# A fused two-block model on one core: a causal mask moved from TensorE to VectorE, a product moved from GpSimd to VectorE, an earlier first block, and new ordering tables

## The chip, the core and the metric

The kernel runs on 1 core of one Trainium2 chip. The metric is device time in microseconds (us) of one launch. Before the change it is 1875.64 us, the median of 3 runs (1875.45 to 1875.77). TensorE multiplies, VectorE and ScalarE do elementwise work, GpSimd does little here, SyncE issues the weight DMAs.

## The reference, cut to what matters

256 positions, width 1024, everything float32, 8 stages in a row:

```python
for l in range(2):
    x = x + 0.5 * swiglu(rms_norm(x), w_gate, w_up, w_down)      # "ffn"
    u = rms_norm(x) @ w_in                                        # "mix": scan, attention, convolution
    y_ssd = y_fwd + y_bwd + xs * d_skip                           # the skip: xs times one number per head
    x = x + concat([y_ssd * silu(z), y_mla, y_conv]) @ w_out
    x = x + 0.5 * swiglu(rms_norm(x), w_gate, w_up, w_down)      # "ffn"
for l in range(2):                                                # "hyb"
    sc = einsum('bhqrd,bhkrd->bhrqk', q, k) * scale               # 8 heads, 2 score maps each
    p = softmax(where(causal, sc, -inf))
    a = p[:, :, 0] - lam * p[:, :, 1]
    x = x + (sigmoid(ga) * (attention(a, v) @ w_a) + sigmoid(gb) * (mlstm @ w_b)) @ w_o
```

## The kernel before, in words

All weights are streamed once, as 601 blocks of (mostly) 128 x 1024 floats, through a ring of 8 buffers `RAW`. Each block is split in two rounded halves so that TensorE can work in its fast format: ScalarE copies `RAW` to `WH` (phase `split`), VectorE subtracts, `WL = RAW - WH`. The activations have the same two halves (`XTH`, `XTL`; `FR` and `HTB` for later inputs). A block is then 12 matmuls of 512 columns (2 rows of weights, 2 halves of the positions, 3 products), or 24 of 256 columns where the output is transposed. A split is made up to 5 blocks ahead of its matmuls.

Everything else (attention heads, scans, convolutions, norms) is cut in small phases, set between the blocks. One Python class, `Order`, writes the one list of phases that all engines follow, each taking its own part of it in that order. It keeps an account of when each engine would be free, from a table of lengths (`WORK`, in nanoseconds / 10, by engine: P, A, V, G), of the lead that each kind of phase gets (`LEAD`) and three numbers per kind of stage (`RULE`). So a change of a number moves phases on all engines at once; an engine never passes over a phase whose input is late.

Names that the prediction uses:

- Start: `flip x` transposes a pair of column blocks of x on TensorE (`bank<-CONSTS,X`), ScalarE makes `XTH` of it, VectorE `XTL`. `xsq` is the sum of squares on ScalarE (`JUNK`). SyncE's loads stand in `SP.program`.
- Mixer attention: `sc` (scores, `bank<-QTK,QTQ`; VectorE's row maximum, `STATS<-bank`, and its negative times the scale, `STATS<-STATS`; ScalarE's exponential, `MP`), `pt` (transposes, `bank<-CONSTS,MP`; ScalarE's copy `MPT`), `pv` (times values, `bank<-MV,MPT`), `mo_a` (VectorE's division, `MO`).
- Mixer scan: `xs` transposes the inputs, `skip` is `XK = XS * D` (GpSimd before), `mid` adds it, `state`, `fin`, `seg`, `apply` are the scan's products.
- Last layers' attention, per head h: `as` (scores: 8 small matmuls from `QT`, for two maps r, and two mask matmuls `bank<-ROUNDED`; VectorE's maxima; ScalarE's 4 exponentials into `PA`), `ap` (VectorE combines both maps into `PC`), `at` (3 transposes `bank<-CONSTS,PC`, ScalarE's copy `PT`), `av` (times values `bank<-VA,PT`, ScalarE's copy `QH`). Head h+2 starts when `at` of head h is placed.

In `as` the mask is part of the sum in PSUM: an identity times a table of 0 and -1e30 is added to the diagonal squares of the scores. VectorE then takes maxima of three squares of 128 columns by one reduction, joins two of them, and multiplies.

Of the kernel before, what the change touches and what calls it, by code (L numbers as in the profile page):

```python
# [54 lines left out]
def constants():  # L55
# [77 lines left out]
class Dry:  # L133
# [15 lines left out]
    tensor_copy = tensor_reduce = reciprocal = memset = tensor_tensor_scan = dma_start = op  # L149


class Lin:


    def __init__(self, key, name, l, ks, step, c0, w, kind, src, pairs=None, after=()):
# [33 lines left out]
}  # L189

TABLE = {
# [41 lines left out]
class Order:  # L233
# [5 lines left out]
    def __init__(self, stages):  # L239
# [15 lines left out]
        for c in (4, 6):  # L255
            self.add("flip", "x", 0, c, 2)
# [2554 lines left out]
```

## Time and profile before

| | value |
|---|---|
| median of runs | 1875.64 us |
| the profiled execution: time | 1878.07 us |
| the profiled execution: span | 1876.3 us |
| TensorE busy | 1857.9 us, 99% |
| VectorE busy | 1219.0 us, 65% |
| ScalarE busy | 1070.4 us, 57% |
| GpSimd busy | 115.6 us, 6% |
| read from HBM | 307 MB, 164 GB/s |

The span is cut into stages as follows: ffn to about 200 us, mixer to 440, two ffn to 795, mixer to 1030, ffn to 1200, first last-layer to 1540, second to the end. A matmul's busy time overlaps that of the next (512 columns are busy for 0.39 us and follow each other every 0.23 us), so a busy TensorE can still hold small losses; waits show as idle time before an instruction, in square brackets, with what ended them.

### The profile page before, as it was taken

The numbers are of one execution on the slowest core, as the hardware profiler recorded it, in microseconds if no ns is written. First come the engines' busy times: TensorE is split into PE (matmuls) and PEld (weight loads), VectorE is DVE, ScalarE is ACT, GpSimd is POOL, SyncE is SP. The second block draws the span as 40 slices with busy tenths as digits, with TensorE's granted clock in tenths as the row PEclk, the third lists the DMA queues.
The fourth block names the chain that finished last, engine by engine and source line by source line (L and its number), as shares of the span: only waits on it lengthen the run. The fifth ranks groups of instructions, "written<-read, shape, count | busy, mean of one in ns | idle before, by whom it ended". The sixth has DMA issues, their size and how long they took to land.

```text
span 1876.3 us, 25102 instructions
## 1 busy us (share of the span) xinstructions
PE 1857.9 (99%) x9898; PEld 1577.6 (84%) x9898; DVE 1219.0 (65%) x1798; ACT 1070.4 (57%) x1585; POOL 115.6 (6%) x91
## 2 busy tenths in 40 slices
PE   9999999999999999999999999999999999999999
PEld 7888998788888888899788888888888788888877
DVE  5655696775555555588776555597666568775755
ACT  5444676755444444476766444465776456667642
POOL 0000111100000000011200000002000000210000
PEclk9999999999999999999999999999999999999999
DMA  7555553245555555554325546554345545534553
GB/s 279 187 180 185 168 165 112 86 140 184 181 186 190 184 180 185 185 175 135 100 93 170 188 151 219 170 182 153 128 149 186 177 161 180 168 125 142 183 180 112
DMA packets 88886, 309.86 MB, mean 165 GB/s; under 512 B 9904, under 2 KB 10544, under 8 KB 88768
## 3 DMA queue, kind: packets, MB, share of 16 engines
q1 hardware_dynamic: 87984, 306.35, 49.7%
q8 instruction: 78, 1.28, 0.3%
q0 software_dynamic: 496, 1.65, 0.2%
q14 instruction: 40, 0.33, 0.1%
q10 hardware_dynamic: 288, 0.25, 0.0%
HBM read 307.16 MB, written 1.05 MB: 164 GB/s over the span
## 4 chain that ended last, share of the span: by engine, by line
PE 96%; DVE 1%; ACT 1%; DMA 1%; issue 0%; SPq 0%; POOL 0%; ACTq 0%; DVEq 0%
PE bank L1096 92%; PE bank L1093 4%; DMA RAW<-in_WALL_dram 1%; DVE WL L1942 0%; ACT WH L1496 0%; DVE XC L2091 0%; DVE MO L2261 0%; ACT MPT L1496 0%; ACT JUNK L1496 0%; DVE STATS L2252 0%; ACT MP L1496 0%; DVE X L2028 0%; ACT XS L1496 0%; SPq L2724 0%; DVE XDD L2298 0%
## 5 line engine op out<-in xcount | busy, mean ns | idle before, releaser
L1942 DVE TENSOR_TENSOR WL<-RAW,WH 128x1024 fp32r<-128x1024 f32 (+3 forms) x601 | 710.1, 1190 | 460.4 <-ACT WH L1496 456.7
L1496 ACT ACTIVATE WH<-RAW 128x1024 fp32r<-128x1024 f32 (+2 forms) x603 | 614.2, 1027 | 493.1 <-PE bank L1096 480.3
L1096 PE MATMUL bank<-WH,XTH 128*128 128x512 f32 (+2 forms) x1440 | 556.8, 387 | 0.7 <-DVE WL L1942 0.7
L1096 PE MATMUL bank<-WL,XTH 128*128 128x512 f32 (+2 forms) x1440 | 547.6, 380 | 0.0
L1096 PE MATMUL bank<-WH,XTL 128*128 128x512 f32 (+2 forms) x1440 | 547.1, 380 | 0.0
L1096 PE MATMUL bank<-WH,FR 128*128 128x512 f32 x1136 | 352.0, 392 | 0.0
L1096 PEld LDWEIGHTS bank<-WL,XTH 128*128 128x128 f32 x1440 | 271.0, 188 | 51.3
L1096 PEld LDWEIGHTS bank<-WH,XTH 128*128 128x128 f32 x1440 | 271.4, 188 | 50.6 <-issue 1.4
L1096 PEld LDWEIGHTS bank<-WH,XTL 128*128 128x128 f32 x1440 | 271.4, 188 | 49.6 <-issue 1.4
L1096 PEld LDWEIGHTS bank<-WH,FR 128*128 128x128 f32 x1136 | 210.3, 188 | 42.4
L1096 PE MATMUL bank<-WL,FR 128*128 128x512 f32 x568 | 222.2, 391 | 0.0
L1096 PE MATMUL bank<-XTH,WH 128*128 128x256 f32 (+1 forms) x528 | 151.4, 287 | 0.0
L1096 PE MATMUL bank<-XTH,WL 128*128 128x256 f32 (+1 forms) x528 | 149.5, 283 | 0.0
L1096 PE MATMUL bank<-XTL,WH 128*128 128x256 f32 (+1 forms) x528 | 149.5, 283 | 0.0
L1096 PEld LDWEIGHTS bank<-WL,FR 128*128 128x128 f32 x568 | 106.8, 188 | 23.7
L1096 PEld LDWEIGHTS bank<-XTL,WH 128*128 128x128 f32 (+1 forms) x528 | 99.6, 189 | 0.6
L1096 PEld LDWEIGHTS bank<-XTH,WH 128*128 128x128 f32 (+1 forms) x528 | 99.6, 189 | 0.6
L1096 PEld LDWEIGHTS bank<-XTH,WL 128*128 128x128 f32 (+1 forms) x528 | 99.5, 188 | 0.4
L2641 POOL TENSOR_TENSOR STATS<-STATS,HALFS 128x1 f32<-128x1 f32 (+2 forms) x36 | 65.5, 1831 | 482.8 <-DVE STATS L2582 168.9
L1096 PE MATMUL bank<-WH,HTB 128*128 128x512 f32 x256 | 80.8, 397 | 3.1 <-DVE WL L1942 3.1
L1496 ACT ACT_TABLE_LOAD x51 | 65.4, 1283 | 4.3 <-PE bank L1096 1.9
L1096 PEld LDWEIGHTS bank<-WH,HTB 128*128 128x128 f32 x256 | 47.9, 188 | 14.7 <-DVE WL L1942 3.5
(316 smaller groups left out, 1676.5 us busy)
## 6 DMA issues: line engine op xcount, KB each, us to landing
RAW<-in_WALL_dram SPq DMA_DIRECT2D x553, 512.0 KB, 3.3
RAW<-in_WALL_dram SPq DMA_DIRECT2D x40, 256.0 KB, 2.6
RAW<-in_WALL_dram SPq DMA_DIRECT2D x8, 448.0 KB, 3.4
X<-in_x_dram SPq DMA_DIRECT2D x4, 256.0 KB, 4.9
out_dram<-X SPq DMA_DIRECT2D x4, 256.0 KB, 2.0
ROWP<-in_ROWP_dram POOLq DMA_DIRECT2D x1, 672.0 KB, 10.3
CONSTS<-in_CST_dram POOLq DMA_DIRECT2D x1, 664.0 KB, 7.9
ROUNDED<-in_CSTR_dram POOLq DMA_DIRECT2D x1, 208.0 KB, 11.7
```

The lines of the kernel that those rows point to most:

```text
L1093: return self.e.transpose(out, in_, self.k.EYE[0:rows, 0:rows])
L1096: return self.e.matmul(out, lhs, rhs, start=start, stop=stop, skip_group_check=True)
L1496: return self.e.activation(out, in_, func, **k)
L1942: self.e.tensor_tensor(lo, raw, hi.bitcast(F32), ALU.subtract).then_inc(*self.up("lo", j))
L2641: self.e.tensor_tensor(st, st, k.HM[:, 0:n], ALU.pow).then_inc(*self.up("rsqrt_pool", key))
```

## The change

1. `as`: the two mask matmuls of a head are gone. VectorE takes, per map r and per block of 128 queries t, one `tensor_tensor_reduce`: it adds the mask (a table in SBUF, `MK`) to the scores in PSUM, writes the sum to `PA` in SBUF and takes the maximum. ScalarE's exponential reads `PA` in place of PSUM. The PSUM bank comes free after VectorE, not after ScalarE.
2. `skip`: the product moves from GpSimd to VectorE, as two phases, and starts after `state_x` of both chunks.
3. Start: the first block's matmuls stand ahead of the last two transposes of x, and the second weight block's DMA ahead of the second half of x. `xsq` stands later.
4. `WORK`, `LEAD`, `RULE` and the rule for when banks come free have other numbers; phases move throughout.

```diff
-    mk = np.concatenate([le, np.ones((128, 128), np.float32), le], 1) / np.float32(8)
+    mk = np.concatenate([np.zeros((128, 128), np.float32), neg, neg], 1)
...
-    "as": "P147 V143 A202", "ap": "V125", "at": "P34 A50", "av": "P68 A40",
+    "as": "P102 V126 A175", "ap": "V137", "at": "P37 A45", "av": "P68 A40",
...
-RULE = {"ffn": (400, 30, 60), "mix": (440, 100, 60), "hyb": (420, 30, 0)}
+RULE = {"ffn": (260, 120, 20), "mix": (440, 340, 60), "hyb": (340, 100, 20)}
...
+    def late_x(self):
+
+        for c in (4, 6):
+            self.add("flip", "x", 0, c, 2)
+            self.add("split", c // 2)
+        self.add("xsq", 0, 0)
+        self.add("split", 4)
+        self.add("xsq", 0, 1)
+        self.add("rstd", 0)
...
         self.ends["block", j] = self.at["P"] + HOP["P"]
+        if j == 0:
+            self.late_x()
...
         def skip():
-            yield [("skip", i, t) for t in range(2)]
+            yield "state_x", i, 0
+            for t in range(2):
+                yield [("skip", i, t)]
...
         for c0, c1, q0, k1 in ((0, 128, 0, 128), (128, 384, 128, 256)):
             for r in range(2):
                 rr = slice(64 * r, 64 * r + 64)
-                self.mm(ps[r][:, c0:c1], k.QT2[rr, h, q0:q0 + 128], k.QT2[rr, 8 + h, 0:k1], c0 == 0, False)
-        for r in range(2):
-            self.mm(ps[r][:, :].rearrange("p (a s) -> p a s", a=2)[:, :, 0:128], k.EYER, k.CUT[:, 1:2, :].to_broadcast([128, 2, 128]),
-                    False, True).then_inc(*self.up("as_pe", (i, h, r)))
+                m = self.mm(ps[r][:, c0:c1], k.QT2[rr, h, q0:q0 + 128], k.QT2[rr, 8 + h, 0:k1], c0 == 0, c0 > 0)
+                if c0:
+                    m.then_inc(*self.up("as_pe", (i, h, r)))
...
-            e.tensor_reduce(mx[:, 3 * r:3 * r + 3], k.PS[k.bank["as", i, h, r]][:, 0:384].rearrange("p (r k) -> p r k", r=3), AX.X,
-                            ALU.max).then_inc(*self.up("as_dve"))
-        w.wait_ge(*self.now("as_dve"))
-        e.tensor_tensor(m3[:, :, 1], m3[:, :, 1], m3[:, :, 2], ALU.max).then_inc(*self.up("as_dve"))
+            for t, c0, c1 in ((0, 0, 128), (1, 128, 384)):
+                m = e.tensor_tensor_reduce(k.PA[:, h % 2, r, c0:c1], k.PS[k.bank["as", i, h, r]][:, c0:c1],
+                                           k.MK[:, 128 - 128 * t:256], 1.0, -3e38, ALU.add, ALU.max,
+                                           accum_out=mx[:, 2 * r + t:2 * r + t + 1])
+            m.then_inc(*self.up("as_dve", (i, h, r)))
...
             if n == 0:
-                first = k.io["WALL"][0:128 * BLK].rearrange("(p n) -> p n", p=128)
+                first, second = (k.io["WALL"][128 * BLK * j:128 * BLK * (j + 1)].rearrange("(p n) -> p n", p=128) for j in range(2))
                 e.dma_start(k.RAW[:, 0, 0:512], first[:, 0:512]).then_inc(*k.sig.landed("raw_first", 0))
                 e.dma_start(k.RAW[:, 0, 512:1024], first[:, 512:1024]).then_inc(*k.sig.landed("raw0", 0))
+                e.dma_start(k.RAW[:, 1, :], second).then_inc(*k.sig.landed("raw1", 1))
```

How instructions stand at three places, before and now (line numbers differ between the two kernels: 1093 and 1106 are transposes, 1096 and 1109 matmuls, 1496 and 1507 ScalarE's operations, 1942 and 1951 the subtraction).

SyncE at the start of the program, before (each row is one or more DMAs; `X` is the input, `RAW` a weight block):

```order
1 L2724 DMA X<-in_x_dram 128x512 x2
2 L2728 DMA RAW<-in_WALL_dram 128x512
3 L2729 DMA RAW<-in_WALL_dram 128x512
4 L2724 DMA X<-in_x_dram 128x512 x2
5 L2736 DMA RAW<-in_WALL_dram 128x1024 x39
```

and now:

```order
1 L2734 DMA X<-in_x_dram 128x512 x2
2 L2738 DMA RAW<-in_WALL_dram 128x512
3 L2739 DMA RAW<-in_WALL_dram 128x512
4 L2740 DMA RAW<-in_WALL_dram 128x1024
5 L2734 DMA X<-in_x_dram 128x512 x2
6 L2747 DMA RAW<-in_WALL_dram 128x1024 x38
```

The second weight block stands ahead of the second half of x. On TensorE the first block's 12 matmuls stand after the first 8 transposes of x instead of after all 16.

VectorE in the first mixer, the second half of its attention heads, before (`STATS<-bank` is a row maximum, two to each pair of heads; `MO` is `mo_a`, `WL` a split; `XK` does not stand on this engine):

```order
166 L2261 TENSOR_TENSOR MO<-bank,STATS 128x2x256
167 L1942 TENSOR_TENSOR WL<-RAW,WH 128x1024
168 L2249 TENSOR_REDUCE STATS<-bank 128x2
169 L2252 SCALAR_TENSOR_TENSOR STATS<-STATS 128x2
170 L2249 TENSOR_REDUCE STATS<-bank 128x2
171 L2252 SCALAR_TENSOR_TENSOR STATS<-STATS 128x2
172 L2249 TENSOR_REDUCE STATS<-bank 128x2
173 L2252 SCALAR_TENSOR_TENSOR STATS<-STATS 128x2
174 L2249 TENSOR_REDUCE STATS<-bank 128x2
175 L2252 SCALAR_TENSOR_TENSOR STATS<-STATS 128x2
176 L1942 TENSOR_TENSOR WL<-RAW,WH 128x1024 x2
```

and now, from the same heads, and further down where `skip` (`XK`) has come to stand:

```order
156 L2258 TENSOR_REDUCE STATS<-bank 128x2
157 L2261 SCALAR_TENSOR_TENSOR STATS<-STATS 128x2
158 L2267 RECIPROCAL STATS<-STATS 128x2x4
159 L2270 TENSOR_TENSOR MO<-bank,STATS 128x2x256
160 L2082 TENSOR_TENSOR PR<-bank,CHC 128x2x256 x2
161 L1951 TENSOR_TENSOR WL<-RAW,WH 128x1024 x2
162 L2258 TENSOR_REDUCE STATS<-bank 128x2
...
195 L2338 TENSOR_TENSOR XK<-XS,ROWP 128x1024
196 L1951 TENSOR_TENSOR WL<-RAW,WH 128x1024
197 L2315 TENSOR_TENSOR YT<-bank,EX 128x512 x2
198 L2338 TENSOR_TENSOR XK<-XS,ROWP 128x1024
```

The first maximum of the later heads (head 5) now stands ahead of `MO` and of two splits, not behind them. On TensorE two blocks of 24 matmuls (the last of `pr`, the first of `yc`) now stand between the scores of head 5 and those of head 4, and the transposes of head 5 come behind both.

ScalarE in the first of the last layers, around the exponentials of head 6 (`PA`; `BO` is an eviction that needs another function table, `PT` and `QH` are the copies of `at` and `av`), before:

```order
543 L1496 ACTIVATE BO<-bank,SUMS 128x512 x2
544 L1496 ACTIVATE PT_108<-bank 128x384 x2
545 L1496 ACT_TABLE_LOAD
546 L1496 ACTIVATE PA,STATS<-bank,STATS 128x128
547 L1496 ACTIVATE PA,STATS<-bank,STATS 128x256
548 L1496 ACTIVATE PA,STATS<-bank,STATS 128x128
549 L1496 ACTIVATE PA,STATS<-bank,STATS 128x256
550 L1496 ACTIVATE QH<-bank 128x2x128 x2
551 L1496 ACTIVATE WH<-RAW 128x1024 x2
```

and now:

```order
537 L1507 ACTIVATE WH<-RAW 128x1024
538 L1507 ACTIVATE PT_108<-bank 128x384
539 L1507 ACTIVATE PA,STATS<-PA,STATS 128x128
540 L1507 ACTIVATE PA,STATS<-PA,STATS 128x256
541 L1507 ACTIVATE PA,STATS<-PA,STATS 128x128
542 L1507 ACTIVATE PA,STATS<-PA,STATS 128x256
543 L1507 ACTIVATE QH<-bank 128x2x128
544 L1507 ACTIVATE PT_108<-bank 128x384
545 L1507 ACTIVATE PA,STATS<-PA,STATS 128x128
```

The eviction `BO` with its table loads has moved behind the heads; the copy `PT` of head 5 now stands behind the exponentials of head 6. On TensorE, between the scores of head 6 and the second product of head 5 (`av 5`), there stood one block of 12 matmuls before, and there stands one now; between the scores of head 6 and `at 6` there stood two blocks, and there stands one, with `as 7` beside it.

## Rows read from the trace of the kernel before

**Rows 1.** The page: engines' busy time.

```profile
PE 1857.9 (99%) x9898; PEld 1577.6 (84%) x9898; DVE 1219.0 (65%) x1798; ACT 1070.4 (57%) x1585; POOL 115.6 (6%) x91
```

**Rows 2.** Waits of TensorE: waited for: us in total, times, longest us.

```profile
PE bank L1096 <- DVE WL L1942: 3.8, 3, 1.6
PE bank L1093 <- ACT MP L1496: 3.7, 2, 1.8
PE bank L1093 <- DMA X<-in_x_dram: 2.3, 2, 2.1
PE bank L1096 <- DVE MO L2261: 0.9, 2, 0.5
PE bank L1096 <- ACT MPT L1496: 0.5, 2, 0.2
```

**Rows 3.** Timeline of the start: start, us, engine, what [idle before <-releaser].

```profile
7.52 0.68 DVE L1937 TENSOR_TENSOR WL<-RAW,WH 128x512 fp32r<-128x512 f32 x1
9.49 1.06 PE L1093 MATMUL bank<-CONSTS,X 128*128 128x128 f32 x8 [2.11 <-DMA X<-in_x_dram]
10.31 0.48 PE L1096 MATMUL bank<-WH,XTH 128*128 128x512 f32 x1
10.65 1.06 ACT L1496 ACTIVATE WH<-RAW 128x1024 fp32r<-128x1024 f32 x1 [1.27 <-DMA RAW<-in_WALL_dram]
19.43 0.50 PE L1096 MATMUL bank<-WH,XTH 128*128 128x512 f32 x1 [0.67 <-DVE WL L1942]
```

**Rows 4.** Timeline of the first mixer, 308 to 315 us.

```profile
308.15 4.75 POOL L2688 TENSOR_TENSOR XK<-XS,ROWP 128x1024 f32<-128x1024 f32 x2 [54.45 <-PE bank L1093]
308.34 2.79 DVE L1942 TENSOR_TENSOR WL<-RAW,WH 128x1024 fp32r<-128x1024 f32 x1
311.06 0.68 DVE L2249 TENSOR_REDUCE STATS<-bank 128x2 f32<-128x512 f32 x1
311.77 1.14 DVE L2252 SCALAR_TENSOR_TENSOR STATS<-STATS 128x2 f32<-128x2 f32 x1
314.30 0.63 PE L1093 MATMUL bank<-CONSTS,MP 128*128 128x128 f32 x4 [1.84 <-ACT MP L1496]
```

**Rows 5.** A group of VectorE by line and shape: busy us, mean ns of one | idle before.

```profile
L1942 DVE TENSOR_TENSOR WL<-RAW,WH 128x1024 fp32r<-128x1024 f32 x553 | 674.8, 1229 | 415.8 <-ACT WH L1496 412.4
```

**Rows 6.** Busy time of a stretch behind rows 4: PE, PEld, DVE, ACT, POOL, PEclk, DMA, GB/s.

```profile
315.00:319.00 4.00, 4.00 (x14) 3.29 (x13) 1.04 (x3) 2.42 (x8) 0.00 (x0) 0.57 0.06 23
```

**Rows 7.** TensorE's timeline, heads 0 and 1 of a last layer.

```profile
1327.43 0.93 PE L1096 MATMUL bank<-QT 64*128 64x128 f32 x8
1328.29 0.51 PE L1096 MATMUL bank<-ROUNDED 128*128 128x256 f32 x2
1329.92 0.39 PE L1096 MATMUL bank<-WH,XTH 128*128 128x512 f32 x1
1335.39 0.86 PE L1093 MATMUL bank<-CONSTS,PC 128*128 128x128 f32 x6
```

**Rows 8.** VectorE's and ScalarE's timelines, the same heads.

```profile
1328.78 1.02 DVE L2540 TENSOR_REDUCE STATS<-bank 128x3 f32<-128x384 f32 x2
1330.23 0.46 ACT L1496 ACTIVATE PA<-bank,STATS 128x128 f32<-128x128 f32 x1 [3.85 <-DVE STATS L2546]
1334.06 0.22 ACT L1496 ACTIVATION_READ_ACCUMULATOR PA<-bank,STATS 128x1 f32 x1
1334.84 0.75 DVE L2565 SCALAR_TENSOR_TENSOR PC<-PA,STATS 128x128 f32<-128x128 f32 x2
```

**Rows 9.** Groups of VectorE that bound the new operation.

```profile
L2177 DVE TENSOR_TENSOR CW<-CW,bank 128x256 f32<-128x256 f32 x8 | 3.0, 414 | 0.0
L2565 DVE SCALAR_TENSOR_TENSOR PC<-PA,STATS 128x256 f32<-128x256 f32 x16 | 7.7, 480 | 0.0
L2172 DVE RECIPROCAL RS<-RS 128x256 f32<-128x256 f32 x2 | 3.5, 1752 | 2.5 <-ACT RS L1496 2.5
```

**Rows 10.** TensorE's timeline, `at 6` of the same layer.

```profile
1379.98 0.49 PE L1093 MATMUL bank<-CONSTS,PC 128*128 128x128 f32 x3
```

More of the change, by code:

```diff
@@ L148 @@
     matmul = transpose = activation = tensor_tensor = tensor_scalar = scalar_tensor_tensor = op
-    tensor_copy = tensor_reduce = reciprocal = memset = tensor_tensor_scan = dma_start = op
+    tensor_copy = tensor_reduce = tensor_tensor_reduce = reciprocal = memset = tensor_tensor_scan = dma_start = op
 class Lin:
@@ L201 @@
 TAKES.update({"as": 2, "msc": 2})
-HOP = {"P": 20, "A": 6, "V": 6, "G": 10}
+FREES = {"seg": "A", "as": "V"}
+HOP = {"P": 20, "A": 6, "V": 6, "G": 35}
 LEAD = {
-    "ffn": {},
-    "mix": {"qk": 300, "mla_head": 60, "rope1": 300, "decay": -50, "states": 60, "segment": 30, "finish": 100, "flips": 30, "conv": 60, "conv2": 100, "evicted": 60},
-    "hyb": {"hq": -200, "diff_head": 150, "sums": -100, "chain": 200, "hb_t": 30, "u": -200, "rows": -50, "hb": 200, "pair": 200, "hconv": -200, "bz": 30, "evicted": -50},
+    "ffn": {
+        "sums": -140, "flips": -80, "evicted": 30, "steps": -100,
+    },
+    "mix": {
+        "qk": 200, "mla_head": 60, "rope1": -70, "decay": -50, "states": 100, "segment": 50, "finish": 100, "flips": 80,
+        "conv": 60, "conv2": 100, "evicted": 60, "sums": 100, "skip": 60, "heads": 150,
+    },
+    "hyb": {
+        "hq": -350, "diff_head": 280, "sums": 40, "chain": -10, "hb_t": -140, "u": 60, "rows": 60, "hb": 380, "pair": 80,
+        "hconv": -50, "bz": -100, "evicted": -130, "flips": -50, "steps": -50, "oan": 100,
+    },
 }
-RULE = {"ffn": (400, 30, 60), "mix": (440, 100, 60), "hyb": (420, 30, 0)}
+RULE = {"ffn": (260, 120, 20), "mix": (440, 340, 60), "hyb": (340, 100, 20)}
 def plain(phase):
@@ L289, in add @@
             since = self.at[step[0]] + HOP[step[0]]
-            if step[0] == "A":
-                first = first or since
+            if step[0] == FREES.get(name):
+                first = since
         for b in self.next_small(name):
-            self.empty[b] = first if name == "seg" else since
+            self.empty[b] = first or since
         self.taken += TAKES.get(name, 0)
@@ L299, in add @@
         return since
+    def late_x(self):
[6 more added lines that the diff above has]
+        self.add("rstd", 0)
+        self.go(self.steps([("evict", ("up", 0, 1)), [("setup2",)], *([("rope", x)] for x in range(5))]))
     def next_small(self, name):
@@ L1440, in as_ @@
         k, w = self.k, self.w
-        ps = [self.tbank(("as", i, h, r), "as_act", (i, h, r))[1] for r in range(2)]
+        ps = [self.tbank(("as", i, h, r), "as_dve", (i, h, r))[1] for r in range(2)]
         for j in range(2):
             w.wait_ge(*self.at("qkf_act", (i, j, h // 2 * 2)))
-        w.wait_ge(*self.at("const5", 0))
         for c0, c1, q0, k1 in ((0, 128, 0, 128), (128, 384, 128, 256)):
@@ L1904, in program @@
             "mo_a": self.mo_a, "mo_var": self.mo_var, "mo_y": self.mo_y, "cum": self.cum,
-            "state_x": self.state_x, "fin": self.fin, "seg": self.seg, "mid": self.mid, "fin_y": self.fin_y,
+            "state_x": self.state_x, "fin": self.fin, "seg": self.seg, "skip": self.skip, "mid": self.mid, "fin_y": self.fin_y,
             "fin_var": self.fin_var, "ift": self.ift, "chain": self.chain, "lam": self.lam, "rope2": self.rope2,
@@ L2321, in seg, with skip @@
             *self.up("et_dve", (i, n)))
+    def skip(self, i, t):
+        k, w, e = self.k, self.w, self.e
+        h16 = lambda a: a.rearrange("p (h x) -> p h x", h=16)
+        for c in (0, 4):
+            w.wait_ge(*self.at("xs_act", (i, t, c)))
+        w.wait_ge(*self.at("xs_pe", (i, 1, 4)))
+        e.tensor_tensor(h16(k.XK[:, t, :]), h16(k.XS[:, t, :]),
+                        k.row("ssd_d", k.layer(i), 16).unsqueeze(2).to_broadcast([128, 16, 64]), ALU.mult).then_inc(
+            *self.up("skip_dve", (i, t)))
     def mid(self, i, t):
         k, w, e = self.k, self.w, self.e
-        w.wait_ge(*self.at("skip_pool", (i, t)))
+        w.wait_ge(*self.at("skip_dve", (i, t)))
         w.wait_ge(*self.at("fin_dve", (i, t, 1, 0)))
@@ L2680, in mo_var @@
         self.rsqrt(("mo", i, t), 8)
-    def skip(self, i, t):
-        k, w = self.k, self.w
-        h16 = lambda a: a.rearrange("p (h x) -> p h x", h=16)
-        for c in (0, 4):
-            w.wait_ge(*self.at("xs_act", (i, t, c)))
-        w.wait_ge(*self.at("xs_pe", (i, 1, 4)))
-        self.e.tensor_tensor(h16(k.XK[:, t, :]), h16(k.XS[:, t, :]),
-                             k.row("ssd_d", k.layer(i), 16).unsqueeze(2).to_broadcast([128, 16, 64]), ALU.mult).then_inc(
-            *self.up("skip_pool", (i, t)))
     def fin_var(self, i, t, g):
```

25 lines of the change are left out of this document (7 added, 18 removed), and 42 rows, old and new, of the table WORK.

## The prediction

> **What bounds the kernel now.** The page first: TensorE is busy 99% of the span, VectorE 65% [rows 1]. Its work is one chain of matmuls, so only three things can move the time: fewer matmuls, fewer waits of TensorE, or new waits. The waits of TensorE come next [rows 2]: the five largest sum to 11.2 us, and each place is found in the timeline by its bracket. Between two matmuls of 512 columns that stand 0.23 us apart and are busy 0.39 us, the first 0.16 us of a wait are hidden, so a wait costs that much more than its row says. Neither VectorE nor ScalarE is the bound of the whole; they matter where TensorE reaches a phase before they have made its input.
>
> **Start.** Before, TensorE makes all 16 transposes of x before its first weight matmul. The last 8 wait 2.11 us for the second half of x (begin 9.49) and the first block begins at 10.31, though its low half was ready at 7.52 + 0.68 = 8.20 [rows 3]. Now it begins at about 8.3. 12 matmuls of 0.227 us last 2.7: 11.0. Then 8 transposes, 10.31 - 9.49 = 0.8: 11.9, if x is there. x and the second weight block have changed places in SyncE's row; they landed by 9.49 and 10.65 [rows 3], so now roughly the reverse, both before 11.0. Blocks 2, 3, 4 then begin at 11.9, 14.6 and 17.3; the fourth began at 19.43 before. Between, ScalarE has two pairs of `XTH` (0.8 each) and two splits (1.06) to do from 11.5, to 15.2, VectorE's `WL` follows by 16.9, so the fourth is not late; the squares, which held it back before, stand behind it. That would be 2.1 us; I take off 0.3 for waits at block 3, whose low half is ready at about the same time as TensorE: -1.8. Ends: -0.5 (x arrives late) and -2.1.
>
> **Mixers.** In each, TensorE waits 1.84 us for an exponential (`MP`) at head 5 [rows 4]; both waits make the 3.7 of [rows 2]. Why was it late? VectorE's subtraction at 308.34 takes 2.79 us, and the small product at 311.77 takes 1.14. The same subtraction takes 1.229 on the mean of 553 [rows 5]. Just there GpSimd works on `XK`, 308.15 to 312.90 [rows 4]. So GpSimd's skip costs VectorE 1.56 us on the first and about 1.0 on the second, 2.5 us on the path to `MP`, more than the wait. The change takes the skip off GpSimd, and moves the place: two blocks now stand between the scores and the transposes of head 5, and its maximum stands ahead of two subtractions. Both alone would be enough. The waits for `MO` (0.9) and `MPT` (0.5) [rows 2] are of the same stretch; the heads are now through before `state` and `fin`, so `MO` is early. 3.7 + 0.9 + 0.5 = 5.1, and 6 x 0.16 hidden, is 6.1. The skip on VectorE costs it 2 x 1.229 = 2.5 us in a mixer, which is what the contention took: VectorE's load is unchanged, and the two products stand beside blocks on which nothing waits for 5 us. New order, new small waits: I give back 0.5. Sum -5.6. Ends: -6.5 and -2.0 (as many waits come back as new).
>
> The Trainium skill (SBUF — State Buffer, "Who interferes with whom") says that a VectorE instruction with two SBUF inputs contends with a GpSimd instruction that reads SBUF, and that one with at most one SBUF input does not. The trace agrees: the reduction from PSUM at 311.06, inside GpSimd's span, takes its usual 0.68 us [rows 4].
>
> **Last layers: the masks.** Two heads of scores take 1329.92 - 1327.43 = 2.49 us, the part without masks 1328.29 - 1327.43 = 0.86 each [rows 7]. 2.49 - 2 x 0.86 = 0.77 a pair, 3.1 a layer, 6.2 in both.
>
> **Last layers: what VectorE pays.** No row has `tensor_tensor_reduce` from PSUM and SBUF. A `TENSOR_TENSOR` of 256 columns with a PSUM input takes 0.414, a `SCALAR_TENSOR_TENSOR` of 256 takes 0.480 [rows 9]; from 256 to 1024 columns the plain form grows from 0.414 to 1.229 [rows 5, 9], 1.06 ns a column, so 128 columns fewer are 0.13 us less. Per head two of 128 and two of 256, each with a read of its maximum. Low end 2 x (0.28 + 0.41) + 4 x 0.05 = 1.6; high end 2 x (0.35 + 0.48) + 4 x 0.2 (ScalarE's own read of an accumulator is 0.22 [rows 8]) = 2.5. I take the product form and short reads: 1.9. Before, VectorE's part was 1330.23 - 1328.78 = 1.45 with the two small operations [rows 8]; now 1.9 + 0.2 = 2.1, so 0.65 us more a head.
>
> The Trainium skill (VectorE: DVE Perf Modes, "Two Vector instructions with no wait between them") counts an operation that also writes its accumulator as two instructions. That speaks for the high end, 2.5, by which each of the two waits below is 0.6 to 1.2 us longer.
>
> **Where TensorE then waits.** (a) Heads 0 and 1, order unchanged: `PC` of head 1 ended at 1334.84 + 0.75 = 1335.59 [rows 8], and `at 1` began 0.36 after 1335.39 [rows 7], 0.16 us of room. Now `PC` comes 0.65 later, 1336.24, and TensorE 0.77 earlier, 1334.98: a wait of 1.25 us. (b) Head 6. Count from the start of `as 4`: scores 0.95, VectorE 2.1, eight exponentials 1334.28 - 1330.23 = 4.05 [rows 8], `PC` of head 5 1.3 later (1335.59 - 1334.28): 8.4. A subtraction, 1.23; head 6 on VectorE 2.1; its exponentials 2.05: 13.8; then `QH` and the `PT` of head 5, 0.85 on ScalarE: 14.6, for which `av 5` waits. TensorE: two heads 1.7, two blocks 5.5, `at 4`, `as 6`, `av 4`, `at 5` 2.4, a block 2.7, `as 7` 0.9: 13.2. Wait 1.4 us, where `at 6` had none [rows 10]. A layer: -3.1 + 1.25 + 1.4 = -0.45; both -0.9. Ends: -6.2 (VectorE and ScalarE in time) and +2.6 (high end: waits 1.85 and 2.6). Taking the `BO` eviction with its table load out from between these heads is already in the count.
>
> The ffn stages differ by one block's place each: 0.
>
> **Sum.** -1.8 - 5.6 - 0.9 = -8.3. The profiled execution took 1878.07, 1.8 beyond its span of 1876.3. In it the granted clock fell right after the wait of rows 4, 315 to 319 at 0.57 on the mean [rows 6], half speed for some 3.4 us: (1 - 0.57) x 4 = 1.7 us, and the second mixer has the same wait without it. So 1878.07 - 1.7 - 8.3 = 1868.1 by the profile, and 1875.64 - 8.3 = 1867.3 by the median, whose 2.4 us less than the profiled time this fall mostly explains. I take 1867.3.
>
> **Rivals.**
> A, the heads are in time: the new waits (a) and (b) don't come, since the exponentials are shorter from SBUF, or VectorE's part is near 1.6 and runs beside the second map's scores. Masks bring all 6.2: -13.6, 1862.0. For: VectorE has 35% idle. Against: (a) had 0.16 us of room.
> B, the mixers give back what they gain: the denser attention stretch (sc, pt, pv of heads 4 to 7 now have one or two blocks less between them) waits anew for `MPT` and exponentials, 2 us a mixer. -1.8 - 1.6 - 0.9 = -4.3, 1871.3. A piece of it is contention that moves: GpSimd keeps the convolution's product, and a subtraction and `XDD` now stand beside it on VectorE; at the price of rows 4 they lose 2.5 us a mixer, covered by the 5.5 us of two blocks ahead of `state`. By the skill's rule named above this loss comes for sure; whether it reaches TensorE is the cover's matter.
> C, slower: the new operation runs far below the plain ones. VectorE's slowest row is `RECIPROCAL`, 1.752 us for 256 columns [rows 9]; at that rate a head costs 5.3 us. Each us beyond 1.9 costs about 4 us a layer, one at (a) twice and one at (b) twice or more. Slower by 0.2% needs waits of 8.7 us a layer instead of 2.65, a head at 3.4 us; at 5.3 the kernel is near 1895.
> D, the change adds up to nothing: the start's gain is lost to x arriving late, mixers as B, head cost near 2.7: 1875.
>
> **How the numbers follow.** Forecast 0.50 (1864.5 to 1870.5), A 0.20, B 0.18, D 0.08, C 0.04. The range reaches to A and past B: 1862.0 to 1873.0, which leaves D, C and the far side of A out. 0.2% of the median is 3.75 us, about what can be told from no change: faster is below 1871.9, slower above 1879.4. Faster: forecast, A and most of B, 0.84; same 0.12; slower 0.04.
>
> **What would show it.** Start: first weight matmul at 8.3, fourth block near 17.5, no wait for `WL` there. Mixers: no `MP` wait of 1.8, subtractions near 1.23 while no GpSimd product of 1024 columns runs. Last layers: VectorE's 8 new instructions in 1.9 us a head; waits before `at 1` and before `av 5` of each layer, for `PC` and `PT`, 1.25 and 1.4 us. I am wrong if these waits are absent or over 3 us, if the mixers show new waits of more than 1 us each, or if the first block doesn't begin before 9.

## The result, and the profile after

The kernel after takes 1872.58 us (median of 20 runs, 1872.08 to 1873.28). The kernel before took 1876.09 us in the 20 runs beside it (1875.45 to 1877.80); its three runs shown earlier had 1875.64. The ratio is 0.9981, with a 95% interval of 0.9975 to 0.9987: 3.5 us faster, where 8.3 were forecast. By the bound of the prediction, 0.2%, this is just no change. The time lies inside the stated range (1862.0 to 1873.0), but at its far end and outside the forecast's own part of it (1864.5 to 1870.5). The profiled execution of after took 1872.58 us, its span is 1870.4.

The same events, in the two profiled executions, show by stage where the time went. Each row is the beginning of one set of transposes on TensorE:

| event | before, us | after, us | shift | what lies since the row above |
|---|---|---|---|---|
| second half of x behind the first ffn | 201.09 | 199.03 | -2.06 | start and first ffn |
| the same behind the first mixer | 421.79 | 418.07 | -3.72 | first mixer: -1.66 |
| behind the two ffn stages | 796.61 | 792.80 | -3.81 | -0.09 |
| behind the second mixer | 1015.66 | 1011.84 | -3.82 | second mixer: -0.01 |
| gate values of the first last layer | 1216.80 | 1212.87 | -3.92 | -0.10 |
| `GA` of the first last layer | 1506.77 | 1501.81 | -4.97 | its attention: -1.05 |
| `GA` of the second last layer | 1843.51 | 1837.63 | -5.88 | -0.91 |

The two mixers are the same work in the same order, and the second gave nothing: 219.05 us before, from one second half of x to the next, and 219.04 after. The first lasted 220.69 before and 219.04 after. The 1.66 us of the first are the fall of the clock [rows 6] (1.7 us by the prediction's own working), which this execution of before has and after has not. So the mixers, from which 5.6 us were expected, gave 0.

The waits of TensorE in after (waited for: us in total, times, longest us), to be read beside [rows 2]:

```profile
PE bank L1109 <- issue: 3.3, 2, 1.7
PE bank L1109 <- DVE WL L1951: 3.1, 2, 1.6
PE bank L1109 <- DVE FR L1964: 3.0, 2, 1.5
PE bank L1106 <- DVE PC L2585: 2.0, 2, 1.0
PE bank L1109 <- DVE BLANK L1925: 1.2, 1, 1.2
PE bank L1109 <- ACT PT L1507: 1.1, 2, 0.6
PE bank L1106 <- ACT IFT L1507: 0.9, 2, 0.5
PE bank L1106 <- ACT QTK L1507: 0.7, 2, 0.3
PE bank L1109 <- DVE WL L1946: 0.9, 1, 0.9
```

`MP`, `MO` and `MPT` are gone, as forecast. In their place stand two rows of 3.3 and 3.0 us, each two times: once in each mixer. The timeline of TensorE shows the places (start, us, engine, what, and in brackets the idle time before). The first is behind the last transposes of the latents, the second behind the last transposes of ys:

```profile
222.14 0.71 PE L1106 MATMUL bank<-CONSTS,MP 128*128 128x128 f32 x5
224.51 0.70 PE L1109 MATMUL bank<-WH,FR 128*128 128x512 f32 x2 [1.67 <-issue]
...
398.10 1.03 PE L1106 MATMUL bank<-CONSTS,XS 128*128 128x128 f32 x8
400.63 0.71 PE L1109 MATMUL bank<-WH,FR 128*128 128x512 f32 x2 [1.50 <-DVE FR L1964]
```

VectorE's timeline says what both wait for, the rounding and remainder (`FR`) of what was just transposed, 223.54 to 224.81 and 399.61 to 401.27; the matmuls start before the last of them is made. For the first place, whose row names no releaser, this is read off the times:

```profile
223.54 1.27 DVE L1964 SCALAR_TENSOR_TENSOR FR<-bank,COLP,FR 128x256 fp32r<-128x256 f32 x3 [2.90 <-ACT FR L1507]
...
399.61 1.66 DVE L1964 SCALAR_TENSOR_TENSOR FR<-bank,COLP,FR 128x256 fp32r<-128x256 f32 x4 [1.28 <-ACT FR L1507]
```

In both places TensorE goes straight from a transpose into the product that needs its result. Before, a weight block that needs neither stood between them (`xbc 1` k2-3 in the one, `wout 1` k2-3 in the other). Counted from start to start (1.94 us from the last transpose at 222.57, 1.77 from the one at 398.86), less the 0.11 us that a transpose takes otherwise, the places cost 1.83 and 1.66 us: 3.5 us a mixer. The three waits that left were 2.00, 0.84 and 0.41 by the same count: 3.2. So these two places alone take back all that the three had cost. The 0.2 us more does not show in the mixer's length; it went in small steps.

In the last layers the two waits of the prediction are there, before `at 1` and before `av 5`:

```profile
1330.62 0.49 PE L1106 MATMUL bank<-CONSTS,PC 128*128 128x128 f32 x3
1332.13 0.52 PE L1106 MATMUL bank<-CONSTS,PC 128*128 128x128 f32 x3 [1.02 <-DVE PC L2585]
...
1368.54 0.93 PE L1109 MATMUL bank<-QT 64*128 64x128 f32 x8
1370.02 0.91 PE L1109 MATMUL bank<-VA,PT 128*128 128x128 f32 x6 [0.55 <-ACT PT L1507]
```

The first costs 1.18 us from start to start (1.02 idle, and 0.16 hidden), the second 0.81; 0.32 more stands before `av 4`, where no idle time shows. The new operation, by line and shape (busy us, mean ns of one | idle before), answers to [rows 9], and ScalarE's exponentials have their own rows:

```profile
L2560 DVE CUSTOM_DVE_ANT_0 PA<-bank,CONSTS 128x256 f32<-128x256 f32 x32 | 13.4, 420 | 0.0
L2560 DVE CUSTOM_DVE_ANT_0 PA<-bank,CONSTS 128x128 f32<-128x128 f32 x32 | 9.1, 285 | 0.0
L2560 DVE DVE_READ_ACCUMULATOR2_ANT STATS<- 128x1 f32 x64 | 5.3, 83 | 0.0
...
L1507 ACT ACTIVATE PA<-PA,STATS 128x256 f32<-128x256 f32 x32 | 18.8, 587 | 0.0
```

The start, first weight matmul and the second half of x, to be read beside [rows 3]:

```profile
8.65 0.50 PE L1109 MATMUL bank<-WH,XTH 128*128 128x512 f32 x1 [0.88 <-DVE WL L1946]
...
11.53 1.04 PE L1106 MATMUL bank<-CONSTS,X 128*128 128x128 f32 x8
```

### The profile page after: what moved, and what is told of

The parts are those of the page before. It is cut to its first block, busy times and chain, and to the rows that moved or that the text cites. A ratio compares the mean times of both kernels' runs of the same rounds, so it can differ in the third digit from the quotient of the medians.

```text
span 1870.4 us, 25085 instructions
## 1 busy us (share of the span) xinstructions
PE 1849.7 (99%) x9866; PEld 1571.6 (84%) x9866; DVE 1223.8 (65%) x1882; ACT 1058.5 (57%) x1575; POOL 112.7 (6%) x87
## 3 DMA queue, kind: packets, MB, share of 16 engines
q0 software_dynamic: 496, 1.65, 0.2%
HBM read 307.16 MB, written 1.05 MB: 165 GB/s over the span
## 4 chain that ended last, share of the span: by engine, by line
PE 95%; DVE 2%; ACT 2%; issue 1%; POOL 0%; DMA 0%; SPq 0%; DVEq 0%; ACTq 0%
PE bank L1109 91%; PE bank L1106 4%; ACT PA L1507 1%; DVE WL L1951 1%; POOL STATS L2661 0%; DVE PA L2560 0%; ACT WH L1507 0%; DMA X<-in_x_dram 0%; DVE PC L2585 0%; DVE STATS L2525 0%; DVE HB L2533 0%; ACT SQB L1507 0%; ACT QT L1507 0%; DVE X L2037 0%; DVE FR L1964 0%
## 5 line engine op out<-in xcount | busy, mean ns | idle before, releaser
L2661 POOL TENSOR_TENSOR STATS<-STATS,HALFS 128x1 f32<-128x1 f32 (+2 forms) x36 | 73.2, 2045 | 620.2 <-DVE STATS L2602 174.1
L1507 ACT ACTIVATE FR<-bank 128x512 fp32r<-128x512 f32 x52 | 28.5, 595 | 50.3 <-PE bank L1106 50.3
```

Of the source, the lines that this page charges most:

```text
L1507: return self.e.activation(out, in_, func, **k)
L2661: self.e.tensor_tensor(st, st, k.HM[:, 0:n], ALU.pow).then_inc(*self.up("rsqrt_pool", key))
```

## The experiments

Times are medians. Runs of the kernel before on the chips of the three sets of experiments had medians of 1876.02, 1875.91 and 1876.17 us. Single medians of one kernel differ by a few tenths of a us, so small differences are told with the trace beside them. "Excess" is again the time from start to start beyond what the same step takes elsewhere.

### e1: the two blocks put back by hand

After planning, one block is moved at two places in each mixer (the kernel after otherwise):

```
+                self.move(("xbc", i, 1), 2, ("uq", i, 0), 0)
+                self.move(("wout", i, 1), 2, ("wout", i, 0), 4)
```

> The kernel after, with one thing moved by hand in each mixer at two places: the weight block `xbc 1` k2-3 stands again between the last transposes of the latents and the first block of `uq`, and the block `wout 1` k2-3 again between the last transposes of ys and `wout 0` k4-5. Everything else keeps its place. Theory 1 (the mixers gave back what they gained because TensorE now goes straight from a transpose into the block that needs its result): both waits go, 0.92 + 1.66 = 2.6 us a mixer, 5.2 in all: 1867.4 us, ratio to before 0.9955. Theory 2 (VectorE is behind in the mixers by about as much, and the wait only moves to the next block): the time stays within 1 us of 1872.6.

Measured: 1871.79 us, ratio to before 0.9976 (0.9967 to 0.9986). Only 0.8 us better than after. Both waits are gone, and others stand there. (The expectations here and in e11 put the place behind the latents at 0.92 us; it is 1.83, so theory 1 promised 3.5 us a mixer and 7.0 in all.) The waits of TensorE in e1:

```profile
PE bank L1117 <- DVE X L2048: 1.9, 3, 0.9
PE bank L1117 <- ACT MP L1518: 1.4, 4, 0.4
...
PE bank L1117 <- DVE QK L2263: 1.1, 2, 0.6
```

The excesses are 0.73 before `qkt` (`QK`), 0.44 and 0.60 at the exponentials of heads 0 and 1, and 1.04 at the next stage's transposes of x: 2.8 us a mixer, of the 3.5 removed; in the trace a mixer is 0.4 us shorter than in after. So theory 1 falls as it was put, with its rival's reason left open: VectorE behind, or the block lacking one step on. The last number speaks for the second. `wout 0` now ends right before the transposes of x, where `wout 1` k2-3 had stood between.

### e2: the start alone

The kernel before with the start of the change:

```
-        for c in (4, 6):
-            self.add("flip", "x", 0, c, 2)
...
+        if j == 0:
+            self.late_x()
...
+                e.dma_start(k.RAW[:, 1, :], second).then_inc(*k.sig.landed("raw1", 1))
```

> The kernel before, with the start of the change alone: the first weight block after eight transposes of x, and the second weight block ahead of the second half of x in the queue of SyncE. Theory: the traces' 2.05 us are the start's own: ratio to before 0.9989, 1.8 to 2.3 us faster. Rival: part of the 2.05 us came from the new order of the first ffn; then under 1.5 us.

Measured: 1875.16 us, ratio 0.9996 (0.9987 to 1.0005). The medians tell nothing. Its runs fall in two groups, near 1874.3 and near 1876.3, as those of before do, and chance sets how many fall in each. The groups go with the mean granted clock of each execution, so like can be compared with like: at 1.000 six executions of e2 have a median of 1874.3 and 22 of before one of 1875.9; at 0.999 it is 1876.2 (five) against 1877.4 (ten). That makes the start worth 1.1 to 1.6 us, below the 1.8 expected. Its trace has its events 2.1 us earlier by the end of the first ffn. e12 asks the same question of a kernel whose runs, but for one, lie in one group.

### e3: the skip on VectorE, nothing moved

The kernel before; the phase keeps its place in the one order from which all engines take theirs. The first row is GpSimd's table of phases, the second VectorE's:

```
-            "lat_var": self.lat_var, "kpe": self.kpe, "qk_sum": self.qk_sum, "mo_var": self.mo_var, "skip": self.skip,
...
+            "seg": self.seg, "skip": self.skip, "mid": self.mid, "fin_y": self.fin_y,
```

> The kernel before, with the skip's two products on VectorE, at the same place of the order. Theory 1 (contention costs what the product costs): VectorE's subtraction at 308 us falls from 2.79 to 1.23 us and the small product from 1.14 to 0.16, but the two products, 2 x 1.22, stand ahead of the maximum of head 5: the wait for the exponential stays at 1.8 +- 0.3 us and the time within 0.5 us of before. Theory 2 (of my prediction's step: the contention is the cause, and VectorE has room): the wait is under 0.6 us and the kernel 2.5 to 4 us faster. What both expect: no fall of the granted clock if the wait is gone.

Measured: 1874.81 us, ratio 0.9993 (0.9984 to 1.0002), 1.2 us below before. The excess before head 5's transposes is 1.72 us in both mixers, where it was 2.00. The timelines of VectorE and, last, TensorE in e3, to be read beside [rows 4]:

```profile
307.13 1.22 DVE L1942 TENSOR_TENSOR WL<-RAW,WH 128x1024 fp32r<-128x1024 f32 x1
308.27 2.35 DVE L2329 TENSOR_TENSOR XK<-XS,ROWP 128x1024 f32<-128x1024 f32 x2
310.54 0.68 DVE L2249 TENSOR_REDUCE STATS<-bank 128x2 f32<-128x512 f32 x1
311.26 0.16 DVE L2252 SCALAR_TENSOR_TENSOR STATS<-STATS 128x2 f32<-128x2 f32 x1
...
312.80 0.63 PE L1093 MATMUL bank<-CONSTS,MP 128*128 128x128 f32 x4 [1.56 <-ACT MP L1496]
```

In its durations this is theory 1: the subtraction takes 1.22 and no longer 2.79, the small product 0.16 and no longer 1.14, and the product itself takes the 2.35 that this saves. GpSimd's product costs VectorE what VectorE would need to do it. Done at this place, on either engine, it makes the maximum of head 5 late. The time is not theory 1's: 1.2 us were gained, and it gave at most 0.5. The two shorter waits make 0.6 of it (a mixer lasts 218.78 and 218.71 us, 219.05 in before's second). The clock makes little: all 11 runs lie within 1874.31 to 1875.26, with no second group, but they are 1.1 us faster also than those of before's executions whose granted clock is 1.000 (1875.9). Where the last 0.5 us came from is not shown.

### e4: the masks on VectorE, nothing moved

The kernel before with the new `as_` of all three engines:

```
-            e.tensor_reduce(mx[:, 3 * r:3 * r + 3], k.PS[k.bank["as", i, h, r]][:, 0:384].rearrange("p (r k) -> p r k", r=3), AX.X,
...
+                m = e.tensor_tensor_reduce(k.PA[:, h % 2, r, c0:c1], k.PS[k.bank["as", i, h, r]][:, c0:c1],
+                                           k.MK[:, 128 - 128 * t:256], 1.0, -3e38, ALU.add, ALU.max,
```

> The kernel before, with the masks of the last layers added on VectorE, nothing else moved. Theory 1 (the two new waits belong to the new operation's length, not to the new order): the two mask products less bring 3.1 us a layer, and waits before `at 1` of 1.2 us and at a later head of 0.8 come: 1.0 us a layer, 2.0 in all, ratio 0.9989. Theory 2 (the old order, which has more between the heads, covers all but the first wait): 1.9 us a layer, 3.7 in all, ratio 0.998.

Measured: 1874.08 us, ratio 0.9990 (0.9981 to 0.9999). In the trace a last layer is 0.99 and 0.84 us shorter. The row of its waits is

```profile
PE bank L1093 <- DVE PC L2562: 3.4, 4, 1.0
```

that is two waits a layer, with excesses of 1.17 (before `at 1`) and 0.86. Theory 1: the waits come with the operation in the old order too.

### e5: the planner's rule as before

```
-RULE = {"ffn": (260, 120, 20), "mix": (440, 340, 60), "hyb": (340, 100, 20)}
+RULE = {"ffn": (260, 120, 20), "mix": (440, 100, 60), "hyb": (340, 100, 20)}
```

> The kernel after, with the second number of the mixers' rule 100 as before instead of 340: the planner then takes the first layer in its list only if it is at most 100 ns later than the earliest, not 340. It puts the block `xbc 1` k2-3 back in front of `uq`, and `wout` back in the order of before, and plans what follows anew (two blocks more stand ahead of `qkt`, two less among the later heads). Theory 1 (the wide rule caused the two new waits, and e1 only failed since blocks moved by hand brought `qkt` and the next stage's transposes too early): no wait of over 0.5 us behind the latents, at `qkt`, at `wout` or at the first transposes of the next x; 2.5 us a mixer, 1867.5 us. Theory 2 (a mixer has fewer covering blocks than places that want one; a block put before one of them lacks at another): the mixers again give about nothing, 1872 +- 1 us, and the waits stand at other phases of the chain from scores to products.

Measured: 1874.48 us, ratio 0.9996 (0.9987 to 1.0005): 1.9 us slower than after. The waits of TensorE:

```profile
PE bank L1109 <- DVE ET L2329: 3.5, 4, 1.5
...
PE bank L1106 <- ACT QTQ L1507: 1.6, 2, 0.8
PE bank L1109 <- ACT ZS L1507: 1.6, 2, 1.2
PE bank L1106 <- DVE MO L2286: 1.3, 2, 0.6
```

No wait behind the latents, at `wout` or at the transposes of x: there theory 1 had it right. But four new places, one behind the other, cost more than the two saved. Theory 2's sentence fits, that a block put before one place lacks at another, though "about nothing" was too kind. The wide rule of the change was not the mistake; it is the better of the two. (The rule counts in units of 10 ns, as `WORK` does: 100 is 1.0 us and 340 is 3.4, not 100 and 340 ns as the expectation has it.) Two of the 11 executions took 1878.7 and 1878.8 us, 4.3 more than the median, at a mean granted clock of 0.997.

### e6: two blocks of the last layers moved by hand

The kernel after, TensorE's order alone:

```
+                self.shift(("bo", i, 0), 0, ("at", i, 1))
+                self.shift(("bz", i, 0), 2, ("av", i, 5))
```

> The kernel after, with two weight blocks of each last layer moved by hand on TensorE alone: `bo` k0-1 from behind the scores of head 3 to between `at 0` and `at 1`, and `bz` k2-3 from behind `at 6` to before `av 5`. Theory 1 (the waits before `at 1` and `av 5` are lateness of VectorE and ScalarE that a block of 3 us covers, and heads 2, 3 and 6 have room for being asked later): both waits go, 1.26 + 0.81 + 0.32 = 2.4 us a layer, 4.8 in all: 1867.8 us. Theory 2 (VectorE and ScalarE are behind through the whole attention stretch, so later scores make later heads late): the waits come back at heads 2 to 7; 1871 us or more.

Measured: 1869.37 us, ratio 0.9963 (0.9950 to 0.9975), 3.2 us better than after. The rows `PC` and `PT` are gone from its waits, and no excess over 0.35 us is left between the gate values and `GA`. Each last layer is 1.7 us shorter than in after, of the 2.3 that theory 1 counted (2.4 by its 1.26 for the first, which is 1.18). The 0.32 before `av 4` still stands, and 0.3 went in small steps. So it is theory 1 with two thirds of its price: the lateness is local, and a block of 3 us covers it.

### e7: the skip back on GpSimd

The kernel after, the phase at its new place but done by GpSimd (e3's edit reversed).

> The kernel after, with the skip's two products back on GpSimd, at the same place of the order. GpSimd has them behind its small operations of 317 us, so they run at about 321 to 326 us. Theory 1 (the place decides, not the engine): a subtraction and `XDD` beside them take about 2.8 us instead of 1.2, VectorE is spared 2.4, the cover of blocks hides both: within 0.5 us of 1872.6. Theory 2 (the contention reaches TensorE here too): waits in front of `state` or of a block of `z`, 1 us or more a mixer, 1874.6 or more.

Measured: 1874.23 us, ratio 0.9989 (0.9980 to 0.9998): 1.65 us slower than after. The timelines of GpSimd, VectorE and TensorE in e7:

```profile
330.01 3.31 POOL L2668 TENSOR_TENSOR CW<-CW,RBC 128x1024 f32<-128x1024 f32 x1 [8.95 <-DVE CW L2110]
333.30 4.74 POOL L2698 TENSOR_TENSOR XK<-XS,ROWP 128x1024 f32<-128x1024 f32 x2
...
333.40 2.88 DVE L2307 TENSOR_TENSOR XDD<-XS,SPT 128x1024 f32<-128x1024 f32 x1
337.40 1.72 DVE L1951 TENSOR_TENSOR WL<-RAW,WH 128x1024 fp32r<-128x1024 f32 x1
339.05 1.28 DVE L2315 TENSOR_TENSOR YT<-bank,EX 128x512 f32<-128x512 f32 x2
...
339.78 1.55 PE L1109 MATMUL bank<-XDD,BTK 128*128 128x512 f32 x3 [0.68 <-DVE YT L2315]
```

The products ran later than I had expected, behind the convolution's product, and met `XDD` at 333.40: 2.88 us where it takes 1.23 otherwise. Everything of VectorE behind it came late, and TensorE waits for `YT` with an excess of 0.84 us in both mixers: 2 x 0.84 = 1.7, the whole difference. So theory 2, at a smaller price than it named. No wait for `MP` came back: the new place alone removes it. At the new place the engine does matter: VectorE does its share when it has time, while GpSimd comes when `XDD` is due.

### e8: the masks back on TensorE

The kernel after with before's `as_` on the three engines (e4's edit reversed).

> The kernel after, with the masks back on TensorE and the maxima on VectorE by plain reductions, at the same places of the order. By e4 and the traces the masks cost 3.1 us a layer and the waits before `at 1` (1.26) and `av 5` (0.81, and 0.32 ahead of it) should go: +3.1 - 2.1 to 2.4 = +0.7 to 1.0 a layer, 1874 to 1874.6 us. Rival: the new order of the heads without the new operation waits as well, since it stands tighter; then +2 us a layer or more, 1876.6.

Measured: 1874.36 us, ratio 0.9989 (0.9980 to 0.9998): 1.8 us slower than after, 1.0 a layer in the trace. Its waits have no row of `PC` or `PT`. So the first sum holds, and the rival falls. The five stretches of scores of a layer last 9.86 us with the masks and 6.48 without (the latter in e4 and e6, where no idle time lies inside them): the masks cost TensorE 3.4 us a layer, and the waits that come with taking them away (1.18 + 0.81 + 0.32) give 2.3 of it back.

### e9, e10: the place at `wout`, and both moves

e9 is the kernel after with

```
+                self.move(("wout", i, 1), 2, ("wout", i, 0), 4)
+                self.shift(("wout", i, 1), 4, ("flip", "x", i + 1, 0, 2))
```

> The kernel after, with two blocks of each mixer's output product moved by hand: `wout 1` k2-3 ahead of `wout 0` k4-5 (as in e1), and also `wout 1` k4-5 ahead of the next stage's first transposes of x, where e1 left a gap of 1.04 us. Both as before. Theory 1 (this place is a question of order alone: two blocks cover two waits): the 1.66 us go and no wait comes at the transposes of x, 3.3 us in all, 1869.3. Theory 2 (blocks are short: what is covered here is open one step on, at the second half of x or at the first block of the next stage): under 1 us gained, 1871.6 or more.

> The moves of e6 and e9 together. They lie in different stages, so they add: 1869.4 by e6, less what e9 gives; by theory 1 of e9 1866.1 us, and by its theory 2 1868.4 or more. This would be the version that beats both kernels.

Measured: e9 1870.16 us, ratio 0.9968 (0.9955 to 0.9980), 2.4 us better than after; e10, with e6's moves as well, 1867.04 us, ratio 0.9951 (0.9939 to 0.9964). 3.2 and 2.4 add to the 5.5 of e10. The largest waits that are left in e10:

```profile
PE bank L1129 <- issue: 3.3, 2, 1.7
PE bank L1129 <- DVE WL L1971: 3.1, 2, 1.6
PE bank L1129 <- DVE BLANK L1945: 1.2, 1, 1.2
PE bank L1126 <- ACT IFT L1527: 0.9, 2, 0.5
PE bank L1126 <- DVE X L2057: 0.9, 3, 0.4
```

Between the theories of e9: the wait of 1.66 is gone, the transposes of x follow without one, and 0.54 us of excess comes before the second half of x. 1.2 us a mixer stay. e10 is 9.1 us faster than before, and beats both kernels.

### e11: the place behind the latents

e10 and

```
+                self.move(("xbc", i, 1), 2, ("uq", i, 0), 0)
+                self.shift(("ch", i), 4, ("qkt", i, 0))
```

> The moves of e10, and `xbc 1` k2-3 ahead of `uq` as in e1, with the block `ch` k4-5 moved from behind the first `qkt` to before it. Theory 1 (the wait behind the latents, 0.92, can be had too if a block also stands before `qkt`): 1.8 us faster than e10 in all. Theory 2 (from the latents to the heads TensorE waits for a chain: the chain's start comes a block of 3 us later and 0.92 us of wait are saved, so about 2 us of lateness reach the heads, whatever block stands where): no wait behind the latents, but waits of together 1 to 2 us at `qkt` and at the exponentials of heads 0 and 1; within 1 us of e10, or slower.

Measured: 1869.29 us, ratio 0.9962 (0.9950 to 0.9975): 2.3 us slower than e10. TensorE in e11, inside `qkt`:

```profile
264.75 0.65 PE L1129 MATMUL bank<-CONSTS,QKX 128*128 128x128 f32 x4
267.25 1.01 PE L1129 MATMUL bank<-CONSTS,QKX 128*128 128x128 f32 x6 [1.85 <-ACT QTK L1530]
```

The wait of 1.83 behind the latents is gone, and 1.97 stand here (0.50 in after). Theory 2: from the latents over `uq`, the norm and the rotation to `qkt` runs a chain that TensorE has to wait for somewhere. The block put ahead of the chain lets its first product start 2.98 us after the last transpose, where it started after 1.94 with the wait. By the order alone e11 loses little: its first mixer lasts 218.19 us against 217.81 in e10, 0.4 more. The greater part of the 2.3 us goes with the clock. All five executions of e10 have a mean granted clock of 1.000; of e11 the one at 1.000 took 1867.64, only 0.6 more than e10, and the others took 1868.52 at 0.999 and 1869.29 to 1869.87 at 0.998. In the second mixer the clock fell in the profiled execution too, in the window of 860 to 864 us (PE, PEld, DVE, ACT and POOL busy, PEclk, DMA share, GB/s), right behind this wait:

```profile
860.00:864.00 4.00, 3.62 (x19) 3.47 (x19) 3.76 (x7) 3.48 (x7) 0.00 (x0) 0.60 0.02 4
```

### e12: the old start

The kernel after with the start of before (e2's edit reversed).

> The kernel after, with the start of before: all sixteen transposes of x ahead of the first weight block, and the loads in the old order. e2 could not tell 0 from 2 us, since its runs fell in two groups 1.8 us apart, as those of before do; the kernel after has none of these. Forecast's term: 1.8 us slower, 1874.4. Theory of e2's profile and of the start's spread in the profiles of before, e3 and e4 (the fourth block begins at 19.43, 18.87 and 19.46, and at 17.3 after): 1.4 to 2.1 slower, 1874.0 to 1874.7. Rival: the start is worth under 1 us, 1873.5 or less.

Measured: 1873.93 us, ratio 0.9989 (0.9980 to 0.9997): 1.35 us slower than after; all runs but one lie within 1873.7 and 1874.4. That one is the profiled, at 1875.37. Its timeline shows a longer wait for x than [rows 3]:

```profile
9.82 1.06 PE L1102 MATMUL bank<-CONSTS,X 128*128 128x128 f32 x8 [2.55 <-DMA X<-in_x_dram]
```

and its window of 12 to 16 us (columns as in e11) a fall of the clock behind it:

```profile
12.00:16.00 4.00, 4.00 (x15) 3.12 (x14) 3.91 (x6) 3.82 (x11) 1.22 (x3) 0.71 1.04 413
```

The start is worth 1.35 us, as e2's like-for-like comparison has it, a little under the range of the theory (1.4 to 2.1) and over the rival's 1.

## Why the prediction was right or wrong

**The whole.** From the kernel after, undoing the start costs 1.35 us (e12) and undoing the masks 1.8 (e8). Their sum of 3.15 leaves 0.35 of the measured 3.5 for all the rest, of which the mixers were to bring 5.6.

**The step that failed: "New order, new small waits: I give back 0.5".** The mixers' waits for `MP`, `MO` and `MPT` went as forecast. But I sized the return at 0.5 us for both mixers together, having followed the order only from the scores on. The order had also changed ahead of `uq` and ahead of `wout`, where a covering block had been taken out from between a transpose and the product that uses it. These two places cost 3.5 us a mixer, 7.0 in both, where the waits that went had cost 6.5. So a mixer takes 219.04 us where it took 219.05, and of the 5.6 us nothing is left. It is one of the signs that the prediction itself named for being wrong: new waits of more than 1 us in each mixer. Rival B had the time nearly right (1871.3 us), but by misses that partly cancel: it left 1.6 us to the mixers, which gave 0, and 0.9 to the last layers, which gave 1.8 to 2.0. It looked for the waits in the heads, where none of them was. e9 shows that the place at `wout` was a slip of the order, worth 1.2 us a mixer; e11 and e5 show that the place behind the latents was not, since what is saved there is paid at `qkt` or later.

**Why `MP` was late: half right.** The contention is as the rows said (e3: 2.79 to 1.22, 1.14 to 0.16). "Both alone would be enough" is wrong for what the first of the two does, taking the skip off GpSimd: with it alone the wait fell from 2.00 to 1.72. Its product took on VectorE what it had cost VectorE. What removed the wait was the other place, as the same sentence had it for its second half; in e7, with the place alone, it does not come. The Trainium skill's rule (SBUF — State Buffer, "Who interferes with whom") held in the traces: the VectorE instructions with two SBUF inputs that took over 0.3 us more than usual stood beside one of GpSimd's products of 1024 columns (`XK` or `CW`). In after itself it still happens, beside the convolution's product on GpSimd, to a product of 16 columns:

```profile
330.05 3.31 POOL L2678 TENSOR_TENSOR CW<-CW,RBC 128x1024 f32<-128x1024 f32 x1 [8.96 <-DVE CW L2110]
331.02 2.38 DVE L2303 TENSOR_TENSOR SPT<-DT,EX 128x16 f32<-128x16 f32 x1
```

That is the contention which rival B said would move; two blocks cover it here, and e7 shows what it costs (0.84 us a mixer) when GpSimd has the skip behind it too.

**Start: mechanism right, size over.** -1.8 was forecast, and -1.35 measured (e12). The first weight matmul begins at 8.65 and not at 8.3, the second set of transposes at 11.53 and not 11.0. The 2.06 us in the comparison of traces hold 0.7 that this one execution of before had lost otherwise: the traces of e3 and e4, with the same start as before, are 1.2 and 0.6 us ahead of it behind the first ffn. Some 0.6 us are lost at 139.59, where TensorE waits for `H` (0.37 us idle); neither of the two has this wait.

**Last layers: -0.9 forecast, -1.8 to -2.0 measured.** The masks bring 3.4 us a layer and not 3.1. (a) 1.25 us was forecast and 1.18 came, but by other terms than mine. The new operation takes no more time on VectorE's path than the old. Its instructions overlap: the next head's begin 1.31 us after this head's, and from the first of them to ScalarE's first exponential it is 1326.31 - 1324.88 = 1.43 us, where before it was 1330.23 - 1328.78 = 1.45 [rows 8]. So "2.1" for VectorE's part is the wrong term, by 0.65. Against it, ScalarE's eight exponentials take 4.37 us from SBUF (1326.31 to the end of the last accumulator's read at 1330.68) where rows 8 gave 4.05, and TensorE finishes the two heads' scores 0.98 us earlier (1.51 us for them, where [rows 7] had 2.49), of which 0.77 was counted. 0.32 later and 0.98 earlier, less 0.16 of room, is 1.14: nearly the same wait. In the sum of (b) the 0.65 stands for each of VectorE's turns and so was too much: 0.81 came, with 0.32 before it, where 1.4 was forecast. Rivals A and C, which hung on the operation's time, are answered: it is short, and the waits come all the same. The Trainium skill (VectorE: DVE Perf Modes, "Two Vector instructions with no wait between them") counts the accumulator's read as an instruction of its own; the trace agrees, it has 64 of them of 83 ns. I drew from that that the long end was near. Since they overlap their neighbours, they added nothing.

**The clock.** That the fall of rows 6 explains the profile against the median was right in kind: the second mixer has the same wait without it. It is a matter of single executions, and each execution's mean granted clock tells them apart. Before, e2 and e4, which have the 2.0 us wait before head 5, have runs in two groups about 1.8 us apart, at 1.000 and 0.999; e4's profile shows the fall where before's does (314 to 318 us at 0.60). After, e1, e3 and e6 to e10 have 1.000 in every execution. But a longest wait under 1.8 us is no safeguard: e5, whose longest is 1.55, has two executions at 0.997, of which there is no trace. Of before's 20 runs five are in the upper group; the other 15 have a median of 1875.80, so the clock makes 0.3 of the 3.5 us and the change does not gain 1.7 us by it.

**Left open.** What made the clock fall in the two long executions of e5, and whence e3 has its last 0.5 us, is not shown. That a planner setting exists which has neither waits at `wout` nor new ones elsewhere was not tried; e9 got there by hand.

## What to carry to other kernels

When the work is a fixed set of blocks laid between chains, count a change of order at every place where a block left a gap, ahead of the stretch of interest as well. The wait removed is measured quickly; what decides is whether the block that covered the gap was taken from somewhere that has a chain of its own. Before moving an operation to another engine to end a contention, ask first whether moving it in time does: here the new place removed the wait, and the engine alone hardly. At the new place the engine counted too: with GpSimd it costs 1.65 us (e7).

## What the runs showed of the hardware

- Two products of 1024 columns with two SBUF inputs on GpSimd (4.75 us for both) stretched a VectorE subtraction of 1024 columns from 1.22 to 2.79 us and a product of 2 columns from 0.16 to 1.14. Another such product of GpSimd (3.31 us) stretched one of 16 columns from 0.17 to 2.38. An instruction that is small loses no less than a large one.
- Adding a table and taking the maximum in one VectorE instruction, from PSUM and SBUF, takes 285 ns for 128 columns and 420 for 256. The accumulator's read of 83 ns begins as the next instruction does, so that a pair steps on by 0.21 and 0.35 us (1324.88, 1325.09, 1325.44).
- ScalarE's exponential over 256 columns takes 587 ns from SBUF; from PSUM it took 550 to 580 (1330.68 and 1333.61 in before). With its accumulator's read, the step from one pair of exponentials to the next is 1.08 us against 0.99.
- TensorE's granted clock fell from its upper level (2.4 GHz) to the lower (1.2 GHz) for a part of four windows, whose means are 0.57 (before), 0.60 (e4), 0.60 (e11) and 0.71 (e12), behind waits of 1.84, 1.84, 1.85 and 2.55 us, but not each time: the second mixer of before and the first of e11 have the same waits with the clock at 1.00.
